# Mixture-of-experts block: the expert bias as two rounded fp32r parts, one full-width product per bank

## The edit

The bias tile `b1_parts` now holds, in fp32r, the rounded bias on partitions 0 to 63 and what the rounding left on partitions 64 to 127, for both halves of the columns (the load brings each row twice, in four transfers; the memset of the tile is gone). ScalarE rounds, VectorE subtracts. `half_ident` is the identity folded into two halves of 32 columns, so that the selector `pick`, now 128 columns of fp32r, picks for the first 64 output columns the rows of the first half and for the last 64 those of the second, both parts at once. One product of 128 partitions and 512 columns fills a bank.

```diff
--- before.py
+++ after.py
@@ -76,11 +76,16 @@
             parts = early.enter_context(nc.sbuf_tensor("parts", [P, NRING, SLOTF], f32r))
         ring = sb("ring", [P, NRING, SLOTF])
         stream = sb("stream", [P, NSTREAM, SLOTF])
+        with ExitStack() as early:
+            early.enter_context(nc.sbuf_tensor("work_before", [P, 5120], f32))
+            b1_parts = early.enter_context(nc.sbuf_tensor("b1_parts", [P, 2, HALF], f32r))
         work = sb("work", [P, 12864])
         x_sb = sb("x_sb", [P, NT, D])
         hn = sb("hn", [P, NT, D])
         gain = sb("gain", [P, D])
         ident = sb("ident", [P, P])
+        pick = sb("pick", [P, 2, SLOT], f32r)
+        half_ident = sb("half_ident", [P, 2, E])
         tri = sb("tri", [P, P])
         ones = sb("ones", [P, P])
         slot_no = sb("slot_no", [P, 2, SLOT])
@@ -170,13 +175,12 @@
         square_dump = cut(7744, D)
 
 
-        b1_sb = cut(4096, 2 * F)
+        b1_rows = cut(4096, 2 * HALF).rearrange("p (g n) -> p g n", g=2)
         xg_rows = cut(0, HALF)
         xgT = cut(512, KD * SLOT).rearrange("p (c q j) -> p c q j", q=2, j=SLOT)
         sel = cut(1024, NT * SLOT).rearrange("p (t j) -> p t j", t=NT)
         gsel = cut(1152, NT * 2 * SLOT).rearrange("p (t q j) -> p t q j", t=NT, q=2)
         gselT = cut(1408, S)
-        pick = cut(1664, SLOT)
         y_sb = cut(7168, HALF)
         lin = cut(7744, HALF)
         up = cut(8256, HALF)
@@ -226,24 +230,24 @@
                 "root_a sq10 std10 sq11 std11 hT10 hT12 h_hi round0 ki0 ki1 round1 qi0 round2 round3 qi1 round4 "
                 "k0 k1 relu0 relu1 relu2 relu3 relu4 relu5 q0 round5 q1 round6 u0 round7 u1 round8 sg0 round9 sg1 "
                 "round10 sg2 round11 sg3 round12 exp0 sg4 round13 sg5 exp1 sg6 sg7 scale PT0a PT0b PT1a PT1b PT1c "
-                "PT1d o0 o1 pT root_b hT20 sq20 std20 hT22 sq21 std21 rexp0 rexp1 combT ppj0 ppj1 ppj2 ppj3 "
+                "PT1d o0 o1 pT b1_hi root_b hT20 sq20 std20 hT22 sq21 std21 rexp0 rexp1 combT ppj0 ppj1 ppj2 ppj3 "
                 "gate_round0 gate_round1 gate_round2 gate_round3 hT30 hT31 gate_round4 gate_round5 gate_round6 "
                 "gate_round7 sq30 std30 hT32 hT33 sq31 std31 sgp0 sqf0 sgp1 sqf1 stdf0 sgp2 sqf2 sgp3 root_c sqf3 "
                 "stdf1").split(),
             "dve": (
-                "rstd10 h10 rstd11 h11 hT11 hT13 h_lo rest0 first_inv wi rest1 rest2 rest3 k2 k3 v rest4 ix0h0 "
+                "half_ident rstd10 h10 rstd11 h11 hT11 hT13 h_lo rest0 first_inv wi rest1 rest2 rest3 k2 k3 v rest4 ix0h0 "
                 "ix0h1 ix0h2 ix0h3 ix0h4 ix0h5 ix0h6 ix0 ix1h0 ix1h1 ix1h2 ix1h3 ix1h4 ix1h5 ix1h6 ix1 tk0m0 "
                 "tk1m0 tk0r0 tk1r0 tk0m1 tk1m1 tk0r1 tk1r1 tk0m2 tk1m2 tk0r2 tk1r2 tk0m3 tk1m3 tk0r3 tk1r3 tk0m4 "
                 "tk1m4 tk0r4 tk1r4 tk0m5 tk1m5 tk0r5 tk1r5 tk0m6 tk1m6 tk0r6 tk1r6 tk0m7 tk1m7 tk0r7 tk1r7 neg0 "
                 "neg1 rest6 rest7 rest8 rest9 rest10 rest11 msk0e msk0o max0 nmax0 msk1a msk1b msk1c msk1d rest12 "
-                "rcp0 P0 max1 nmax1 rest13 rcp1 P1 y1a y1b yp0 yp1 yp2 yp3 ya0 ya1 ya2 ya3 x1a h20 x1b h21 hT21 "
+                "rcp0 P0 max1 nmax1 rest13 rcp1 P1 y1a y1b yp0 yp1 yp2 yp3 ya0 ya1 ya2 ya3 b1_lo x1a h20 x1b h21 hT21 "
                 "rstd20 x1c h22 x1d h23 hT23 rstd21 l0 l1 top0 top1 nm t4 mr0 mr1 mask em rs rr gt cmax p1 p2 "
                 "sel_first pm1 gm1 pm2 gm2 pm3 gm3 over osum pairs gate_rest0 x2a h30 x2b h31 hp_rest0 gate_rest2 "
                 "hp_rest1 x2c h32 gate_rest4 x2d h33 gate_rest6 hp_rest2 hp_rest3 rstd30 rstd31 pl0 x30 pl1 x31 "
                 "sum0 rstdf0 out00 out01 pl2 x32 pl3 x33 sum1 rstdf1 out10 out11").split(),
             "pool": (
                 "eps ident0 ident tri0 tri ones slot_no pad iota inv_min causal0 causal1 rest5 s2 s4 s8 s16 mx0 "
-                "mx1 mx2 mx3 fix0 fix1 fix2 fix3 mixed causal_neg0 causal_neg1 m0 m1 m2 m3 b1_zero lpad endcol "
+                "mx1 mx2 mx3 fix0 fix1 fix2 fix3 mixed causal_neg0 causal_neg1 m0 m1 m2 m3 lpad endcol "
                 "gate_rest1 gate_rest3 gate_rest5 gate_rest7").split(),
         }
         STEP_SEM = {e: sem(f"{e}_step") for e in STEPS}
@@ -455,12 +459,12 @@
                     .then_inc(*tell("pool", f"m{i}"))
 
             g.dma_start(proj_sb, ple_proj_w[0].rearrange("(k p) n -> p k n", p=P)).then_inc(proj_in, 16)
-            g.memset(b1_sb, 0.0).then_inc(*tell("pool", "b1_zero"))
             pool.wait_ge(*done("pe", "pT"))
             g.dma_start(b2_halves[0], exp_b2[0, :, 0:HALF]).then_inc(b2_in, 16)
             g.dma_start(router_sb[:, :, :], router_w[0].rearrange("(k p) e -> p k e", p=P)).then_inc(router_in, 16)
-            pool.wait_ge(*done("pool", "b1_zero"))
-            g.dma_start(work[0:E, 4096:4096 + 2 * F], exp_b1[0]).then_inc(b1_in, 16)
+            b1_v = exp_b1[0].rearrange("e (g q n) -> q e g n", g=2, q=2)
+            for i in range(4):
+                g.dma_start(b1_rows[E * i:E * (i + 1), :, :], b1_v[i % 2]).then_inc(b1_in, 16)
             g.memset(lpad[:, :, E:E + 4], FILL).then_inc(*tell("pool", "lpad"))
             g.memset(pos[:, :, MAXIT:MAXIT + 1], -1.0)
             g.memset(gate[:, :, MAXIT:MAXIT + 1], 0.0).then_inc(*tell("pool", "endcol"))
@@ -573,6 +577,8 @@
                 evacuate(f"o{t}", oT[:, :, t * P:(t + 1) * P], bank[6 + t][:, :].rearrange("p (c s) -> p c s", s=P))\
                     .then_inc(*tell("act", f"o{t}"))
             evacuate("pT", pT[:, :, :], pair(0)).then_inc(*tell("act", "pT"))
+            act.wait_ge(b1_in, 64)
+            a.activation(b1_parts[:, :, :], b1_rows, ACT.Copy).then_inc(*tell("act", "b1_hi"))
             a.activation(small[:, 0:1], eps[:, :], ACT.Sqrt).then_inc(*tell("act", "root_b"))
             for t in range(NT):
 
@@ -654,6 +660,9 @@
             v = nc.vector
 
 
+            dve.wait_ge(*done("pool", "ident"))
+            v.tensor_tensor(half_ident[:, :, :].rearrange("p q e -> p (q e)"), ident[:, 0:2 * E], ident[:, 2 * E:4 * E], ALU.add)\
+                .then_inc(*tell("dve", "half_ident"))
             dve.wait_ge(gain_in, 16)
             for t in range(NT):
                 dve.wait_ge(*done("act", f"std1{t}"))
@@ -784,6 +793,9 @@
                                 sgT[:, KD + 2 * i:KD + 2 * i + 2, :], ALU.mult).then_inc(*tell("dve", f"ya{i}"))
 
 
+            dve.wait_ge(*done("act", "b1_hi"))
+            v.tensor_tensor(b1_parts[DH:P, :, :], b1_rows[DH:P, :, :], b1_parts[DH:P, :, :].bitcast(f32), ALU.subtract)\
+                .then_inc(*tell("dve", "b1_lo"))
             dve.wait_ge(gain2_in, 16)
             for i in range(4):
                 t, half = i // 2, slice((i % 2) * HALF, (i % 2 + 1) * HALF)
@@ -839,7 +851,7 @@
             for t in range(NT):
                 last = v.tensor_scalar(sel[:, t, :], slot_no[:, 0, :], pos[:, t, 0:1], rstd[:, t:t + 1], ALU.is_equal, ALU.mult)
             last.then_inc(*tell("dve", "sel_first"))
-            v.tensor_copy(pick[:, :], ident[:, 0:1].broadcast_to([P, SLOT])).then_inc(picked, 1)
+            v.tensor_copy(pick[:, :, :], half_ident[:, :, 0:1].broadcast_to([P, 2, SLOT])).then_inc(picked, 1)
 
             for i in range(1, S // SLOT):
                 v.tensor_scalar(pos[:, :, i * E:(i + 1) * E], pos[:, :, 0:E], float(SLOT * i), None, ALU.subtract)\
@@ -877,7 +889,8 @@
                 last.then_inc(sel_ready, 1)
 
                 dve.wait_ge(ring_used[ODD], turn)
-                v.tensor_copy(pick[:, :], ident[:, bass.ds(e_next, 1)].broadcast_to([P, SLOT])).then_inc(picked, 1)
+                v.tensor_copy(pick[:, :, :], half_ident[:, :, bass.ds(e_next, 1)].broadcast_to([P, 2, SLOT]))\
+                    .then_inc(picked, 1)
 
                 dve.wait_ge(ring_used[KD - 1], turn)
                 v.tensor_scalar(lin, lin_ps, 7.0, None, ALU.min).then_inc(lin_ready, 1)
@@ -1216,7 +1229,7 @@
             pe.wait_ge(xg_ready, 1)
             turn_block(xg_ps, xg_rows).then_inc(xg_turned, 1)
             embed(3)
-            pe.wait_ge(b1_in, 16)
+            pe.wait_ge(*done("dve", "b1_lo"))
             pe.wait_ge(*done("act", "combT"))
 
             def scatter(t):
@@ -1243,8 +1256,8 @@
 
                 w1_parts = [(ps, q, 2 * i + q) for i, ps in enumerate((lin_ps, up_ps)) for q in range(2)]
                 pe.wait_ge(picked, turn)
-                for ps, q, n in w1_parts:
-                    mm(ps[q * SLOT:(q + 1) * SLOT, :], pick[:, :], b1_sb[:, n * HALF:(n + 1) * HALF],
+                for i, ps in enumerate((lin_ps, up_ps)):
+                    mm(ps, pick[:, :, :].rearrange("p q j -> p (q j)"), b1_parts[:, i, :],
                        start=True, stop=False, skip_group_check=True)
                 pe.wait_ge(xgT_ready, turn)
                 for k in range(KD):
```

## What the kernel has to compute

```python
def _moe(h, router_w, router_b, w1, b1, w2, b2):
    logits = (h @ router_w + router_b).astype(jnp.float32)
    top_val, top_idx = lax.top_k(logits, TOP_K)            # 4 of 32
    gate = jax.nn.softmax(top_val, axis=-1)
    comb = ...                                             # (token, expert) gates
    out = jnp.zeros_like(h)
    for e in range(N_EXPERTS):
        gu = h @ w1[e] + b1[e]                             # b1: (32, 2048)
        g_lin, up = jnp.split(gu, 2, axis=-1)
        g_lin = jnp.minimum(g_lin, SWIGLU_LIMIT)
        up = jnp.clip(up, -SWIGLU_LIMIT, SWIGLU_LIMIT)
        act = (up + 1.0) * (g_lin * jax.nn.sigmoid(SWIGLU_ALPHA * g_lin))
        out = out + comb[..., e:e + 1] * (act @ w2[e] + b2[e])
    return out
```

## Baseline

| what | value |
|---|---|
| time, median of 3 runs | 1193.64 us (1191.98 to 1194.21) |
| span of the profiled execution | 1190.8 us |
| PE busy | 1129.0 us (95%) |
| DVE, ACT, POOL busy | 267.1, 175.8, 50.8 us |
| chain that ended last, by engine | PE 50%, DMA 25%, SPq 18%, ACT 2%, DVE 2%, issue 2% |
| all transfers | 437.89 MB, mean 368 GB/s |
| L1255 (w1 products from the ring) | 319.6 us busy, 31.3 us idle before them, for ring<-in_exp_w |
| L1247 (bias products) | 62.0 us busy, 256 instructions of 605 ns |

### Profiler output for the unedited kernel

How to read it: one execution, slowest core, us unless ns; L and a number is a source line. 1 busy time by engine, 2 the same in 40 slices (tenths; PEclk the granted TensorE clock), 3 DMA queues, 4 the chain that set the end, 5 groups by cost and what they waited for, 6 DMA issues and landing times.

```text
span 1190.8 us, 13923 instructions
## 1 busy us (share of the span) xinstructions
PE 1129.0 (95%) x5541; PEld 490.5 (41%) x5541; DVE 267.1 (22%) x545; ACT 175.8 (15%) x283; POOL 50.8 (4%) x56
## 2 busy tenths in 40 slices
PE   8999999999999999999999999999999999999976
PEld 8999844333333333333333333333333333333335
DVE  3755113111111121111111111111111111111155
ACT  4446203000000000100000000000000000000045
POOL 0160020000000000000000000000000000000021
PEclk8999999999999999999999999999999999999989
DMA  8554875998999999999999999999999999999960
GB/s 263 167 175 171 349 265 204 398 419 309 418 418 417 417 418 417 418 418 418 418 418 418 418 418 418 418 418 418 418 418 417 418 418 418 418 418 418 418 254 36
DMA packets 94141, 437.89 MB, mean 368 GB/s; under 512 B 7940, under 2 KB 23816, under 8 KB 61320
## 3 DMA queue, kind: packets, MB, share of 16 engines
q1 hardware_dynamic: 93176, 434.19, 90.7%
q0 software_dynamic: 944, 3.41, 0.8%
HBM read 436.52 MB, written 1.05 MB: 367 GB/s over the span
## 4 chain that ended last, share of the span: by engine, by line
PE 50%; DMA 25%; SPq 18%; ACT 2%; DVE 2%; issue 2%; DVEq 0%; ACTq 0%
DMA ring<-in_exp_w 21%; PE bank L1255 14%; PE bank L1289 11%; SPq L285 10%; SPq L287 8%; PE bank L997 7%; PE bank L1226 3%; PE bank L1197 3%; DMA stream<-in_ple_gate_w 2%; PE bank L1151 2%; PE bank L1247 2%; PE bank L1204 1%; PE bank L1127 1%; PE bank L1116 1%; ACT work L605 1%
## 5 line engine op out<-in xcount | busy, mean ns | idle before, releaser
L1255 PE MATMUL bank<-ring,work 128*64 128x512 f32 x1408 | 319.6, 597 | 31.3 <-DMA ring<-in_exp_w 31.3
L1289 PE MATMUL bank<-ring,work 128*64 128x512 f32 x1024 | 227.8, 597 | 7.8 <-ACT work L605 7.8
L1255 PEld LDWEIGHTS bank<-ring,work 128*64 128x64 f32 x1408 | 95.5, 136 | 251.9 <-issue 158.7
L601 ACT ACTIVATE work<-work 128x512 f32<-128x512 f32 x32 | 20.2, 630 | 785.4 <-DVE work L883 785.4
L1289 PEld LDWEIGHTS bank<-ring,work 128*64 128x64 f32 x1024 | 70.9, 137 | 144.2 <-issue 128.8
L1255 PE MATMUL bank<-stream,work 128*64 128x512 f32 x512 | 112.6, 592 | 0.0
L892 DVE COPY work<-bank 128x512 f32<-128x512 f32 x32 | 22.1, 692 | 299.2 <-PE bank L1289 299.2
L880 DVE COPY work<-ident 128x64 f32 (+1 forms) x32 | 6.3, 195 | 360.7 <-PE bank L1255 360.7
L997 PE MATMUL bank<-parts 128*128 128x256 f32 x672 | 83.9, 289 | 0.0
L997 PEld LDWEIGHTS bank<-parts 128*128 128x128 f32 x672 | 83.4, 197 | 0.7 <-issue 0.7
L1255 PEld LDWEIGHTS bank<-stream,work 128*64 128x64 f32 x512 | 36.9, 137 | 73.0 <-issue 73.0
(11 more groups left out here) (203 smaller groups left out, 717.0 us busy)
## 6 DMA issues: line engine op xcount, KB each, us to landing
ring<-in_exp_w SPq DMA_DIRECT2D x304, 1024.0 KB, 22.4
stream<-in_exp_w SPq DMA_DIRECT2D x64, 1024.0 KB, 19.7
work<-in_exp_w SPq DMA_DIRECT2D x16, 1024.0 KB, 22.8
stream<-in_w_in SPq DMA_DIRECT2D x15, 1024.0 KB, 8.0
stream<-in_w_out SPq DMA_DIRECT2D x2, 2048.0 KB, 8.5
stream<-in_ple_gate_w SPq DMA_DIRECT2D x2, 2048.0 KB, 23.6
stream<-in_w_branch_pool SPq DMA_DIRECT2D x1, 2048.0 KB, 8.6
stream<-in_w_branch_attn SPq DMA_DIRECT2D x1, 2048.0 KB, 7.7
```

The lines of the kernel that those rows point to most:

```text
L1255: last = mm(ps[q * SLOT:(q + 1) * SLOT, :], xgT[:, k % 4, k // 4, :], rows[:, n * HALF:(n + 1) * HALF], start=False, stop=(k == KD - 1), s ...
L1289: last = mm(y_ps[q * SLOT:(q + 1) * SLOT, :], actT[:, k % 4, k // 4, :], w2u[:, k % 2, q * HALF:(q + 1) * HALF], start=(k == 0), stop=(k = ...
```

## Expected

Weight transfers set the pace from about 500 us; before 290 us they wait for units TensorE has not yet freed. Products -4.2 us and preparation +1.0 us gave -3.2 us: 1190.4 us, range 1187.9 to 1193.4.

## Measured

The edit hardly moved the run time (-0.4%).

The kernel with the change takes 1187.55 us (median of 8 runs, 1186.92 to 1191.42), the kernel before, run beside it, 1193.54 us. The medians lie 6.0 us apart; the ratio, which is worked out over all the runs, is 0.996 with a 95% interval of 0.9948 to 0.9972: 4.8 us faster, between 3.3 and 6.2 us. Run again later, beside other runs of the kernel before, it gave 1188.44 us against 1192.24 us, a ratio of 0.9969 (0.9955 to 0.9983), 3.7 us faster.

The account below looks back on a forecast made before the run.

Parts of the forecast that it names:

- only three turns count: Loop over experts: of 32 turns only three reach the end, as transfers wait for TensorE's releases before 290 us.
- 4.2 us saved, three times 1.4 us: First three expert turns: shorter bias products save 4.2 us, which 5.8 us of idle transfer time can hold.
- 1.0 us for the preparation of the bias: Ahead of the expert loop: late residual sum, some 3.5 us hidden by TensorE's transposes, about 1 us remains.
- 45 us of TensorE time: All 32 expert turns: 1.4 us less TensorE time in each, 45 us in all.
- The saving per turn: Bias products of an expert turn: 1.87 us becomes about 0.48 us, 1.4 us saved.
- 0.12 us for an fp32r product of 256 columns: First stage: 384 such products took 46.27 us; from this, two bias products of 512 columns take about 0.48 us.
- the doubled bias load land late: Preparation: twice the bytes must land, where the old load landed about 170.5 us; 3 us later still would use up the gain.
- delay the residual sum by 4 to 5 us: VectorE's residual sum, before at 170.19 us: bias load, rounding and subtraction, the last two about 1.1 us each, come first.
- What the sum left out: Whole kernel: the forecast's sum was -4.2 us for the products and +1.0 us for the preparation, -3.2 us.

Follow-up runs that it names:

- the second trace after: The kernel after, unchanged, run once more beside other runs of the kernel before: 1188.44 us against 1192.24 us, ratio 0.9969 (0.9955 to 0.9983).

## Afterwards

### Why the prediction was right: only three turns count, though each saves 0.15 us less than forecast

**The main cause.** The forecast was 4.2 us saved, three times 1.4 us, less 1.0 us for the preparation of the bias: 3.2 us faster. The kernel is faster because the bias products of turns 1 to 3 are shorter, and because the transfers of expert weights wait in those turns for units that TensorE frees. In seven traces, with turns of 26.7, 28.0 or 28.1 us later on, the time from the start of turn 3's w1 products to the end was 927.6 to 928.0 us. So the end moves with the start of turn 3 and with nothing behind it. From 290 us on the transfers run at 418 GB/s with a share of 1.02 in the kernels before and after alike; from 265 to 290 us their share is 0.77 before and 0.88 after. With the four old products put back on the new preparation, the kernel took 1.0007 (0.9992 to 1.0021) times the time before: the gain is the products'.

**Most of the saving is lost, and where.** The forecast said that 45 us of TensorE time would be saved and only three turns' worth reach the end. TensorE's busy time fell by only 30 us: the bias products went from 62.0 to 23.1 us, but the w1 products, all three kinds together, count 474.1 us instead of 462.4 us (the reason is not shown). The wait for the ring's weights rose from 31.3 to 47.2 us. In the chain of waits the queue of weight transfers takes over after 391 us instead of 511 us. Both ways of giving time back bear this out: 5.5 us more in turns 1 and 2 cost 6.9 or 8.0 us, while 42 us more over turns 3 to 32 cost 0.6 or 1.7 us, by the second or the first comparison of the kernel after with the kernel before.

**The saving per turn was put at 1.4 us and is 1.25 us.** The forecast took 0.12 us for an fp32r product of 256 columns from the first stage, and so 0.48 us for two of 512. In the chain of waits the gap between w2 and w1 fell from 2.23 to 0.83 us, which is just 1.40 us, bias 1.87 to 0.46 us; but the whole turn fell by 1.25 us, from 27.97 to 26.71 us. The chain puts the missing 0.15 us on the w1 products behind, 13.88 us instead of 13.73 us (with the old products put back, 13.73 us again). By the starts in the timeline they are only 0.05 us longer, and the way to them is 1.30 us shorter. So the turn's 1.25 us is measured in both views; which product loses the 0.15 us, and why, is not shown. So three turns give 3 x 1.25 = 3.75 us, not 4.2 us.

The Trainium skill, FP8 and Floating Point Precision, TensorE Precision Notes, has true fp32 making 4 passes through the array. The traces agree: the w_out products, full-width fp32 of 512 columns, took 14.00 us for 16 (0.875 us each) at a clock of 1.00, and fourteen fp32r products of 512 columns took 3.21 us (0.229 us each), a factor of 3.8. The old bias products, half as wide, took 1.87 us for four, as much as two full-width ones at 0.875 us and a little, so they count as if they ran in pairs. By these rows two banks cost 8 x 0.23 us before and 2 x 0.23 us after.

**The preparation was put at 1.0 us and costs 0.7 to 1.1 us, except where a slow stretch hides it.** The forecast had the doubled bias load land late, the rounding and the subtraction delay the residual sum by 4 to 5 us, and TensorE's transposes feel about 1 us of it. The load landed at 171.8 us; rounding took 1.06 us, subtraction 1.22 us; the sum began at 174.14 us instead of 170.19 us, in an execution that was 1.5 us ahead by then, and at 175.20 us in the second trace after, which was level with the trace before. The transposes stand in two pieces with 0.60 us of wait between them. From the start of the longest group of w_out products (14.00 us each time) to the start of the last one it was 14.87 us before (162.95 to 177.82 us), 15.84 us after (161.75 to 177.59 us), 15.58 us in the second trace after (163.07 to 178.65 us), and 15.96 us with the old products on the new preparation (161.25 to 177.21 us). That is +0.97, +0.71 and +1.09 us. In two further traces that group took 15.70 us at a lower granted clock (0.93 from 160 to 185 us), and the transposes followed without a wait, once with the subtraction moved behind the first residual halves and once with it in its place: there the preparation costs TensorE nothing. With the move the time was 0.9952 of before, against 0.996 and 0.9969 without, with overlapping intervals, so what the move returns stays open. The Trainium skill, DMA: Bandwidth & Descriptors, Queues, rings and completion order, has each DMA engine go round robin between the queues that have work. No run here separates the queues; the traces show only that the bias load was under way for about 13 us beside the weights (13.5 and 13.1 us in the two traces after).

**What the sum left out is the clock before turn 3.** The terms as measured give -3.75 us and +0.7 to 1.1 us, so about -2.7 to -3.1 us. The two comparisons gave -4.8 us (-3.3 to -6.2) and -3.7 us (-2.0 to -5.4). The second interval holds the sum; the first misses it by 0.3 to 0.7 us at the least, and its middle by about 2 us. In the two profiled executions first compared, the span fell by 4.8 us, of which the clock explains about 2.3 us: the fp32r products from 20 us on took 14.14 us for 96 before (granted clock 0.72 from 20 to 30 us) and 13.11 us after (0.83), and with the group ahead of them put everything 1.5 us earlier; and the granted clock from 185 to 195 us was 0.83 before and 1.00 after, which made the way from the w_out products to turn 1 another 0.9 us shorter than the bias products account for. These 2.3 us are the chance of two executions and not the change: three traces of the same instructions up to turn 1 started turn 1 at 201.80, 204.26 and 206.91 us. The runs say much the same when those of the kernel after, first and second comparison, and those of the kernel before beside the later runs are grouped by their mean granted clock. At 0.988 the kernel before took 1194.5 us (12 runs) and the kernel after 1191.2 us (2 runs), at 0.990 it was 1191.6 us (9) and 1188.9 us (8), at 0.991 1191.6 us (18) and 1187.3 us (5): 2.8 to 4.3 us at an equal clock, and a step of 0.001 of the mean clock is worth about 1 us. The eight runs after of the first comparison had a mean of 0.9905, the twelve of the second 0.9898. Whether the change also makes such drops rarer on average isn't settled; the second comparison does not need it.

**The clock did not eat the gain.** TensorE now idles 5.1 us in the 60 us of a pair of turns (1000 to 1060 us) instead of 3.5 us, and the granted clock, the level of 2.4 GHz, stayed at 1.00 from 235 to 1100 us in all seven traces; the drops lie ahead of that and near the end (0.66 from 1150 to 1160 us in the trace before, 0.84 in the one after).

### What to carry to other kernels

In a loop that streams weights at the full rate of the transfers, ask until when a faster engine still sets the release of buffers. Read it as the last stretch in which the share of the transfers is below its steady value; only what is saved ahead of it counts, here 3 turns of 32. Ahead of it time counts in full as long as TensorE is what the rest waits for: 2.75 us put into a turn came out as 2.75 us, while the wait behind the preparation, 0.7 to 1.1 us, was gone in an execution in which the products beside it ran 1.7 us longer. To see it in traces, compare the time from that point to the end between variants: if it stays equal to 0.4 us while single turns change by 1.4 us, the point is found. Where a term of 1 us is to be judged, compare stretches of the traces at the same granted clock, not spans, and take whole turns: the border between two overlapping groups moves with the view.

### What the runs showed of the hardware that was not expected

- The same instructions reach turn 1's w1 products at 201.80, 204.26 or 206.91 us, depending on where the granted clock dropped; behind turn 3 the traces agree to 0.4 us. The second set of runs of the kernel after went from 1186.85 to 1193.0 us, a spread of the same size. The w2 products of one turn took 7.09 us at a clock of 1.00 and 8.05 us at 0.87 (222.6 to 230.7 us).
- A lower clock on TensorE can hide another engine's delay: with the w_out products at 15.70 us instead of 14.00 us, the wait of the transposes behind the late residual sum (0.60 us in the first trace after) did not appear.
